# Hybrid attention and MoE block: v and gate of three retention heads, and v of the first head pairs, as products of 512 weight columns

## The chip, the cores and the metric

The kernel is one program on one NeuronCore of a Trainium2 chip. The metric is the device time of one execution in microseconds, as the median of several executions on the same chip. All inputs come from HBM, 589.79 MB in one execution, and the output (256 x 2048 float32) goes back to it.

## The reference

One transformer block for 256 tokens of width 2048, float32, batch 1, depth 1. What matters here:

```python
mod = c_act @ w_ada[l] + b_ada[l]                       # 2048 x 12288, one row
h = modulate(rmsnorm(x, norm_mix_w[l]), shift_m, scale_m)
proj = h @ w_in[l]                                      # 256 x 2048 by 2048 x 7168
qa, ka, va, qr, kr, vr, gr = jnp.split(proj, splits, axis=-1)
attn = moba_attention(...)                              # 8 heads of 128
ret = multiscale_retention(...)                         # 4 heads of 256
ret_out = merge_heads(rmsnormed ret) * ret_norm_w[l] * jax.nn.silu(gr)
mix = jnp.concatenate([merge_heads(attn), ret_out], axis=-1) @ w_out[l]
x = x + gate_m * mix
h2 = modulate(rmsnorm(x, norm_ffn_w[l]), shift_f, scale_f)
x = x + gate_f * hier_moe(h2, ...)                      # 32 experts, two for each token
return rmsnorm(x, norm_final_w)
```

Each retention head has q, k, v and gate, 256 columns of `w_in` each. Its answer is the decayed product of q and k, by v, normed, and multiplied by silu(gate).

## The kernel before

The program is written engine by engine; each has its own list of instructions, and semaphores are all that ties them. The order on each engine comes from a loop over steps t that all of them share.

**Quarters.** The product with `w_in` is cut into 28 groups g: twelve for four pairs of attention heads (q, k, v of a pair), then sixteen for four retention heads (q, k, v, gate of a head). Head r has steps 48 + 16r to 63 + 16r: four steps for q, four for k, four for v, four for gate. A group has 256 weight columns, and is cut along the 2048 rows of `w_in` into four quarters of 512 rows; a quarter is a step. Steps 0 to 23 go over the first six groups in an order of their own (`quarter_of`, L78 to L83). Steps 112 to 143 are the product with `w_out`.

**Precision.** Float32 weights are split in two: ScalarE rounds a quarter to `w_hi` (`split_hi`, L1227 to L1233), VectorE subtracts to `w_lo` (`split_lo`, L1471 to L1475), and TensorE adds three products, hi by hi, hi by lo and lo by hi. q and k come out transposed, with the weights as the stationary side (`transposed_quarter`, L841; 24 products of 256 moving columns a quarter). v and gate come out with tokens on partitions, so that the weights are the moving side (`row_quarter`, L855 to L865; 24 products of 256 moving columns). `out_quarter` (L867) moves 512 columns, in 12 products a quarter.

**Buffers.** `w_hi` and `w_lo` hold four quarters. `split_hi(t)` waits until TensorE has used quarter t - 4 (`split_used`), `split_lo(t)` waits for `split_hi(t)`, and TensorE's quarter t waits for `w_lo_ready`. A semaphore in TensorE's quarter says at its last product that it is used.

**Transfers.** A unit u of `w_in` is four quarters (2 MB, four transfers, L553); a unit of `w_out` is one transfer of 2 MB (L560). With each unit goes one piece of `w_ada` (2 MB, L527). They share a ring of four slots and one queue, SP's, in the order w u, ada u - 4 (`transfer_order`, L54). The w of unit u takes the slot of unit u - 2, and so waits for `w_lo_ready` of step 4u - 5; the `w_ada` piece waits for VectorE's sums of the same step (`ada_done`).

**VectorE's list.** In each step from 20 to 143 it does `split_lo(t)`, then one sum over a quarter of a `w_ada` piece (`ada_part(t - 16)`, L1527), then what attention, retention or the router want in that step. The piece of unit u is first used in step 4u (L1517 waits for it). Step 62 makes `mix_lo` for the first half of the mix (L1560), step 96 the router's scaled weights (L1635 to L1642), step 121 `mix_lo` for the second half, without which TensorE can't do step 120.

**Retention.** Of head r: TensorE's scores after quarter 8 of the head (L919, L921), VectorE's decay in step 12 (L1569), the product with v after quarter 12 (L926 to L928, called PV below), ScalarE's squares and root in the next head's steps 1 and 2 (L1303, L1307), VectorE's norm in step 3 (L1584, L1586) and product with the gate in step 4 (L1591), TensorE's transposes after the next head's quarter 2 (L932), and VectorE's copy to `mixT` in step 6 (L1595).

**After it.** From step 144 on, TensorE and VectorE make the routing, and then loop over experts, whose 12 MB of weights each come through the same queue (L617, L621).

```python
            def split_hi(t):

                u, qr = t // 4, t % 4
                if qr == 0 or u < G_IN:
                    await_w(act, u, qr)
                wait(act, split_used, t - 3)
                nc.scalar.copy(split_part(w_hi, t), quarter(t)).then_inc(w_hi_ready, 1)
```

## Time and profile before

| | before |
|---|---|
| three runs, us | 1490.59, 1491.5, 1496.14 |
| median, us | 1491.5 |
| profiled execution, us | 1490.99 |
| its span, us | 1489.2 |
| busy share of the span: PE, VectorE, ScalarE | 75%, 49%, 17% |
| mean DMA rate, share of time at which it moves | 396 GB/s |
| granted TensorE clock, mean | 0.891 |

The profiled execution has a span of 1489.2 us from first to last instruction, and 1.8 us around it. Times inside the trace count from the span's start. Steps 12 to 111 run from 118 to 435 us, the product with `w_out` to about 545 us, and the rest is the routing and the experts.

### The profile page before, as it was taken

What the parts mean: (1) busy time and instruction counts of PE and PEld (TensorE: products, weight loads), DVE (VectorE), ACT (ScalarE), POOL (GpSimd) and SP (SyncE); (2) the same over time, 40 slices, a digit from 0 to 9 for tenths busy, and PEclk for the clock granted to TensorE, in tenths of its full rate; (3) what the DMA queues carried; (4) which work ended last, traced back from release to release, by engine and by line L of the source; (5) the groups of instructions that cost most, each with busy time, mean ns of one, the idle gap of its engine ahead of it and who ended that gap; (6) DMA issues with size and microseconds to landing.
All of it is one profiled execution on the core that took longest, in us unless ns stands there. A gap on an engine that the chain in (4) does not pass through costs nothing.

```text
span 1489.2 us, 24308 instructions
## 1 busy us (share of the span) xinstructions
PE 1118.8 (75%) x10158; PEld 724.1 (49%) x10158; DVE 735.4 (49%) x1129; ACT 259.5 (17%) x419; POOL 14.6 (1%) x35
## 2 busy tenths in 40 slices
PE   5999999999999998666566656665665666566655
PEld 2569999999997883222222222322232222232222
DVE  1318887878988955633323322332333233223335
ACT  2315544544443430000000000000000000000002
POOL 2000001000000000000000000000000000000000
PEclk9999999999999999778888878887888788878888
DMA  9999998999999998999999999999999999999996
GB/s 365 401 405 381 329 330 320 323 349 339 343 384 355 373 386 346 428 429 429 427 429 429 428 428 428 428 430 429 428 427 428 429 429 429 429 428 427 427 427 263
DMA packets 113758, 589.79 MB, mean 396 GB/s; under 512 B 8596, under 2 KB 54676, under 8 KB 80168
## 3 DMA queue, kind: packets, MB, share of 16 engines
q1 hardware_dynamic: 112104, 585.51, 96.7%
q10 hardware_dynamic: 1600, 3.51, 0.6%
q8 instruction: 41, 0.67, 0.2%
q14 instruction: 13, 0.11, 0.0%
HBM read 586.58 MB, written 2.41 MB: 396 GB/s over the span
## 4 chain that ended last, share of the span: by engine, by line
DMA 52%; PE 43%; SPq 2%; DVE 1%; issue 1%; ACT 1%; DVEq 0%; ACTq 0%
DMA ring<-in_w 46%; PE bank L1065 12%; PE bank L852 11%; PE bank L863 9%; DMA ring<-in_w_ada 6%; PE bank L874 4%; PE bank L761 1%; SPq L617 1%; PE bank L745 1%; PE bank L959 0%; PE bank L795 0%; SPq L641 0%; PE bank L1106 0%; SPq L520 0%; PE bank L1078 0%
## 5 line engine op out<-in xcount | busy, mean ns | idle before, releaser
L1065 PE MATMUL bank<-ring,c_route 128*32 128x256 f32 x3968 | 311.0, 483 | 226.6 <-DMA ring<-in_w 215.6
L1868 DVE TENSOR_TENSOR xs<-xs,bank 128x512 f32<-128x512 f32 x248 | 153.8, 682 | 429.9 <-PE bank L1164 429.9
L1065 PEld LDWEIGHTS bank<-ring,c_route 128*32 128x32 f32 x3968 | 161.2, 138 | 399.2 <-issue 358.8
L1474 DVE TENSOR_TENSOR w_lo<-ring,w_hi 128x1024 fp32r<-128x1024 f32 x136 | 166.1, 1223 | 86.3 <-ACT w_hi L1233 85.7
L1233 ACT CAST w_hi<-ring 128x1024 fp32r<-128x1024 f32 x136 | 142.3, 1049 | 234.4 <-PE bank L852 100.2
L1527 DVE SCALAR_TENSOR_TENSOR ring<-ring,c_act 128x1024 f32<-128x1024 f32 x120 | 153.6, 1280 | 9.0 <-DMA ring<-in_w_ada 9.0
L1402 ACT ACTIVATE buf_a<-bank 64x256 f32<-64x256 f32 x32 | 12.1, 377 | 836.1 <-PE bank L1065 810.8
L852 PE MATMUL bank<-h_hi,w_hi 128*128 128x256 f32 x512 | 147.0, 287 | 0.0
L852 PE MATMUL bank<-h_hi,w_lo 128*128 128x256 f32 x512 | 144.8, 283 | 0.0
L852 PE MATMUL bank<-h_lo,w_hi 128*128 128x256 f32 x512 | 144.8, 283 | 0.0
L1164 PE MATMUL bank<-buf_a 32*128 32x512 f32 x496 | 74.1, 668 | 83.1 <-DVE xs L1868 77.8
L1106 PE MATMUL bank<-ring,buf_a 128*32 128x512 f32 x992 | 115.9, 596 | 16.9 <-issue 12.1
L863 PE MATMUL bank<-w_hi,h_hi 128*128 128x256 f32 x384 | 111.2, 290 | 0.0
L863 PE MATMUL bank<-w_hi,h_lo 128*128 128x256 f32 x384 | 109.3, 285 | 0.0
L863 PE MATMUL bank<-w_lo,h_hi 128*128 128x256 f32 x384 | 109.3, 285 | 0.0
L852 PEld LDWEIGHTS bank<-h_hi,w_hi 128*128 128x128 f32 x512 | 98.2, 192 | 6.2 <-issue 6.1
L852 PEld LDWEIGHTS bank<-h_lo,w_hi 128*128 128x128 f32 x512 | 98.2, 192 | 0.3 <-issue 0.2
L852 PEld LDWEIGHTS bank<-h_hi,w_lo 128*128 128x128 f32 x512 | 98.2, 192 | 0.0
L1164 PEld LDWEIGHTS bank<-buf_a 32*128 32x128 f32 x496 | 20.0, 189 | 122.0 <-DVE xs L1868 103.9
L863 PEld LDWEIGHTS bank<-w_hi,h_hi 128*128 128x128 f32 x384 | 74.4, 194 | 1.8 <-issue 1.7
L863 PEld LDWEIGHTS bank<-w_hi,h_lo 128*128 128x128 f32 x384 | 74.3, 194 | 0.2
L863 PEld LDWEIGHTS bank<-w_lo,h_hi 128*128 128x128 f32 x384 | 74.3, 193 | 0.0
(291 smaller groups left out, 1024.7 us busy)
## 6 DMA issues: line engine op xcount, KB each, us to landing
ring<-in_w SPq DMA_DIRECT2D x186, 2048.0 KB, 22.7
ring<-in_w_ada SPq DMA_DIRECT2D x32, 2048.0 KB, 12.4
ring<-in_w_in SPq DMA_DIRECT2D x88, 512.0 KB, 6.3
ring<-in_w_ada SPq DMA_DIRECT2D x32, 1024.0 KB, 17.3
ring<-in_w_out SPq DMA_DIRECT2D x8, 2048.0 KB, 9.5
ring<-in_w_in SPq DMA_DIRECT2D x8, 1024.0 KB, 17.3
buf_g<-in_w_in SPq DMA_DIRECT2D x4, 1024.0 KB, 17.1
buf_g<-in_w SPq DMA_DIRECT2D x2, 2048.0 KB, 13.4
```

The source lines that it names most:

```text
L617: sp.dma_start(slot_512(j), w13_v[m][:, e, 8 * hf:8 * hf + 8, :].rearrange("p o k n -> p (o k) n")).then_inc(moe_in[j], 16)
L745: mm(bank[:, 0:P], ones[:], ident[:], start=True, stop=True)
L852: last = mm(pair[h], W[pw][:, qr, col:col + P], H[ph][:, 4 * kb + k, :], start=first, stop=end)
L863: last = mm(pair[b], H[ph][:, 4 * kb + k, b * P:(b + 1) * P], W[pw][:, qr, k * CW:(k + 1) * CW], start=first, stop=end)
L874: last = mm(pair[b][:, :], mix[ph][:, 8 * hf + 2 * qr + k, b * P:(b + 1) * P], W[pw][:, qr, k * 512:(k + 1) * 512], start=(hf, qr, k, pw, ...
L1065: last = mm(h_ps[g:g + CAP, 0:DE // 2], xe[:, 8 * hf + k, :], w[m][:, k, f * (DE // 2):(f + 1) * (DE // 2)], start=hf == 0 and k == 0, sto ...
L1106: last = mm(y_ps[CAP * q:CAP * (q + 1), :], ggT[:, 2 * k + hf, :], w[:, k, q * 512:(q + 1) * 512], start=hf == 0 and k == 0, stop=hf == 1 ...
L1164: last = mm(add_ps[q][:, :], comb[rows, b * P:(b + 1) * P], yg[rows, :], start=True, stop=True)
L1233: nc.scalar.copy(split_part(w_hi, t), quarter(t)).then_inc(w_hi_ready, 1)
L1474: v.tensor_tensor(split_part(w_lo, t), quarter(t), split_part(w_hi, t), ALU.subtract).then_inc(w_lo_ready, 1)
L1527: v.scalar_tensor_tensor(out=sum_, in0=slot_2048(n)[:, kk, cols], scalar=c_act[:, k:k + 1], in1=sum_, op0=ALU.mult, op1=ALU.add).then_inc( ...
L1868: last = v.tensor_tensor(piece, piece, add_ps[(2 * j + half) % 4][:, :], ALU.add)
```

## The change

v and gate of heads 0, 1 and 2 are computed together. Both have the same stationary side (the tokens), so one product moves 512 weight columns, 256 of v and 256 of gate, into the two halves of one PSUM bank. For that, steps 8 to 15 of such a head take the quarters of v and gate in turn (v 0, gate 0, v 1, gate 1, and so on), and each even step does both quarters, in 24 products of 512 columns, where there were 48 of 256. It waits for the weights of both, and says at its end that both are used. The same is done in steps 8, 20 and 22 for v of the first two attention pairs, whose quarters already lay side by side.

Since v is complete four steps later, PV moves from step 12 to step 18 (after the next head's quarter 2), the squares, root, norm, gate product, transposes and the copy to `mixT` each move by six steps, for heads 0 to 2. Head 3 stays as it was. The PSUM banks of the groups are dealt out anew (`bank_pair`, `bank_column`), and the waits for a free bank with them (`banks_free`).

```diff
@@ def quarter_of(t):
+    r, i = divmod(t - 12 * PAIRS, 16)
+    if 0 <= r < RHEADS - 1 and i >= 8:
+        return 3 * PAIRS + 4 * r + 2 + i % 2, (i - 8) // 2
     return divmod(t, 4)
...
+def both_rows(t):
+
+    if t in (8, 20, 22):
+        return True
+    r, i = divmod(t - 12 * PAIRS, 16)
+    return 0 <= r < RHEADS - 1 and i in (8, 10, 12, 14)
+
+
+def retention_at(t, when, later=6):
+
+    return [r for r in range(RHEADS) if t == 12 * PAIRS + 16 * r + when + (later if r < RHEADS - 1 else 0)]
...
+            def both_row_quarters(t):
+
+                (g, kb), qr = quarter_of(t), t % 4
+                for b in range(NB):
+                    out_ = (group_ps[g % 3] if g < EARLY else group_ps[bank_pair(g)])[b]
+                    for k in range(4):
+                        for pw, ph in PARTS:
+                            last = mm(out_[:, :].rearrange("p (s n) -> p s n", s=2),
+                                      H[ph][:, 4 * kb + k, b * P:(b + 1) * P], W[pw][:, qr:qr + 2, k * CW:(k + 1) * CW],
+                                      start=(kb, k, pw, ph) == (0, 0, 0, 0) and g >= EARLY, stop=(kb, k, pw) == (3, 3, 1))
+                last.then_inc(split_used, 2)
...
@@ TensorE's retention_work(t)
-                if at_ == 12:
+                for r in retention_at(t, 12):
                     pe.wait_ge(decayed, r + 1)
-                    pe.wait_ge(p_out, 2 * g + 6)
+                    pe.wait_ge(p_out, 2 * (3 * PAIRS + 4 * r) + 6)
+                    wait(pe, ret_y, r)
...
-                if at_ == 2 and r > 0:
-                    pe.wait_ge(ret_y, r)
+                for r in retention_at(t, 18):
+                    pe.wait_ge(ret_y, r + 1)
...
@@ TensorE's loop over steps
             for t in range(QT):
-                pe.wait_ge(w_lo_ready, t + 1)
+                paired = both_rows(t)
+                if t == 0 or not both_rows(t - 1):
+                    pe.wait_ge(w_lo_ready, t + 1 + paired)
...
+                if paired:
+                    both_row_quarters(t)
+                elif t > 0 and both_rows(t - 1):
+                    pass
```

**TensorE, end of the head's step 8, before.** `bank` is PSUM, L863 is `row_quarter`, L919 and L921 are the scores of q and k.

```order
L863 MATMUL bank<-w_lo,h_hi 128x256
L919 MATMUL bank<-buf_g 128x256 [waits mix_act,p_out]
L919 MATMUL bank<-buf_g 128x256
L921 MATMUL bank<-buf_g 128x128 x2
L863 MATMUL bank<-w_hi,h_hi 128x256 [waits w_lo_ready]
```

**The same place in the change.** L910 is `both_row_quarters`, L965 and L967 are the scores.

```order
L910 MATMUL bank<-w_lo,h_hi 128x512
L965 MATMUL bank<-buf_g 128x256 [waits mix_act,p_out]
L965 MATMUL bank<-buf_g 128x256
L967 MATMUL bank<-buf_g 128x128 x2
L910 MATMUL bank<-w_hi,h_hi 128x512 [waits w_lo_ready]
```

The products are twice as wide, TensorE's list is 360 rows shorter (2915 against 3275), and the scores now stand after two quarters where they stood after one.

**VectorE, head 3, steps 103 to 106, before.** L1474 is `split_lo`, L1527 the sum over a quarter of a `w_ada` piece; a wait for `arrived` is one for a piece to land, here step 104's.

```order
L1474 TENSOR_TENSOR w_lo<-ring,w_hi 128x1024 [waits w_hi_ready]
L1527 SCALAR_TENSOR_TENSOR ring<-ring,c_act 128x1024 [waits ada_done,arrived1]
L1474 TENSOR_TENSOR w_lo<-ring,w_hi 128x1024 [waits w_hi_ready]
L1527 SCALAR_TENSOR_TENSOR ring<-ring,c_act 128x1024 [waits ada_done]
L1474 TENSOR_TENSOR w_lo<-ring,w_hi 128x1024 [waits w_hi_ready]
```

**The same place in the change,** from step 103's `ms` on (L1642). L1539 is `split_lo`, L1592 the sum, L1645 and L1648 are head 2's norm, L1653 its product with the gate.

```order
L1642 TENSOR_SCALAR ms<-sumsq 128x2 [waits ret_sq]
L1539 TENSOR_TENSOR w_lo<-ring,w_hi 128x1024 [waits w_hi_ready]
L1592 SCALAR_TENSOR_TENSOR ring<-ring,c_act 128x1024 [waits ada_done,arrived1]
L1539 TENSOR_TENSOR w_lo<-ring,w_hi 128x1024 [waits w_hi_ready]
L1592 SCALAR_TENSOR_TENSOR ring<-ring,c_act 128x1024 [waits ada_done]
L1645 RECIPROCAL rinv<-rt 128x2 [waits ret_rt]
L1648 TENSOR_SCALAR buf_g<-bank,rinv 128x256 [waits ret_turned,dve_step]
L1648 TENSOR_SCALAR buf_g<-bank,rinv 128x256
L1539 TENSOR_TENSOR w_lo<-ring,w_hi 128x1024 [waits w_hi_ready,dve_step]
L1592 SCALAR_TENSOR_TENSOR ring<-ring,c_act 128x1024 [waits ada_done]
L1653 TENSOR_TENSOR buf_g<-buf_g 128x512 [waits p_out]
```

Head 2's norm and gate product stood in steps 99 and 100, and now stand in 105 and 106, behind step 104's wait for a piece to land.

## Rows read from the trace of the kernel before

**Rows 1.** The page, chain that ended last, shares of the span

```profile
DMA 52%; PE 43%; SPq 2%; DVE 1%; issue 1%; ACT 1%; DVEq 0%; ACTq 0%
```

**Rows 2.** Stretches: start:end, length, busy us of PE, PEld, DVE, ACT, POOL, clock, DMA share, GB/s

```profile
424.00:428.00 4.00, 4.00 (x31) 3.84 (x30) 3.54 (x4) 1.31 (x2) 0.00 (x0) 1.00 0.62 206
428.00:463.00 35.00, 33.11 (x170) 26.97 (x168) 25.36 (x27) 17.20 (x21) 0.00 (x0) 1.00 1.03 405
```

**Rows 3.** Chain of waits in order of time: start us, us, what

```profile
376.35 0.43 PE bank L926 x2
...
386.28 8.64 PE bank L852 x72
...
413.94 8.65 PE bank L863 x72
...
426.20 31.76 DMA ring<-in_w_ada x2
...
460.41 1.20 DVE ring L1527
461.60 2.21 DVE mix_lo L1560
...
506.57 8.21 PE bank L874 x36
```

**Rows 4.** Waits of PE between 370 and 560 us

```profile
PE bank L874 <- DVE mix_lo L1560: 2.8, 1, 2.8
```

**Rows 5.** ScalarE in order of time: start us, us, line, what [idle before <-releaser]

```profile
455.74 1.99 ACT L1233 CAST w_hi<-ring 128x1024 fp32r<-128x1024 f32 x2
```

**Rows 6.** VectorE in order of time, splitting and summing

```profile
423.75 1.23 DVE L1474 TENSOR_TENSOR w_lo<-ring,w_hi 128x1024 fp32r<-128x1024 f32 x1 [0.45 <-ACT w_hi L1233]
424.89 1.28 DVE L1527 SCALAR_TENSOR_TENSOR ring<-ring,c_act 128x1024 f32<-128x1024 f32 x1
```

**Rows 7.** VectorE in order of time, sums that waited for a piece to land

```profile
305.52 1.28 DVE L1527 SCALAR_TENSOR_TENSOR ring<-ring,c_act 128x1024 f32<-128x1024 f32 x1 [1.41 <-DMA ring<-in_w_ada]
...
316.98 1.28 DVE L1527 SCALAR_TENSOR_TENSOR ring<-ring,c_act 128x1024 f32<-128x1024 f32 x1 [1.35 <-DMA ring<-in_w_ada]
...
403.98 1.28 DVE L1527 SCALAR_TENSOR_TENSOR ring<-ring,c_act 128x1024 f32<-128x1024 f32 x1 [0.46 <-DMA ring<-in_w_ada]
```

**Rows 8.** VectorE in order of time, the router's and retention's extra work

```profile
379.87 0.17 DVE L1635 TENSOR_TENSOR shift<-mod_raw,b_col 128x16 f32<-128x16 f32 x1
...
382.95 1.23 DVE L1474 TENSOR_TENSOR w_lo<-ring,w_hi 128x1024 fp32r<-128x1024 f32 x1
...
390.01 0.17 DVE L1584 RECIPROCAL rinv<-rt 128x2 f32<-128x2 f32 x1
...
391.13 1.22 DVE L1474 TENSOR_TENSOR w_lo<-ring,w_hi 128x1024 fp32r<-128x1024 f32 x1
...
393.46 0.69 DVE L1591 TENSOR_TENSOR buf_g<-buf_g 128x512 f32<-128x512 f32 x1
...
398.73 0.87 DVE L1595 TENSOR_SCALAR buf_b<-bank,ret_w 128x256 f32<-128x256 f32 x2
...
417.96 0.62 DVE L1569 TENSOR_TENSOR buf_g<-bank,buf_g 128x256 f32<-128x256 f32 x2
```

**Rows 9.** SP's queue in order of time, first issue of a unit

```profile
375.90 2.56 SPq L553 DMA_DIRECT2D ring<-in_w_in  x4
...
388.94 2.56 SPq L553 DMA_DIRECT2D ring<-in_w_in  x4
...
412.18 0.37 SPq L560 DMA_DIRECT2D ring<-in_w_out  x1
...
425.01 0.37 SPq L560 DMA_DIRECT2D ring<-in_w_out  x1
```

**Rows 10.** Chain of waits around the first attention pair

```profile
154.59 1.05 ACT w_hi L1233
...
164.48 0.88 PE bank L898 x6
```

More of the change, by code:

```diff
@@ L82, in quarter_of, with bank_pair, bank_column @@
         return i // 4 + 3 * (i % 2), 2 * half + i // 2 % 2
+    r, i = divmod(t - 12 * PAIRS, 16)
+    if 0 <= r < RHEADS - 1 and i >= 8:
+        return 3 * PAIRS + 4 * r + 2 + i % 2, (i - 8) // 2
     return divmod(t, 4)
 def last_quarter(g):
-    return 2 * EARLY + 4 * (g % 3) + 3 if g < EARLY else 4 * g + 3
+    if g < EARLY:
+        return 2 * EARLY + 4 * (g % 3) + 3
+    r, m = divmod(g - 3 * PAIRS, 4)
+    if 0 <= r < RHEADS - 1 and m == 2:
+        return 4 * g + 7
+    return 4 * g + 3
+def both_rows(t):
[5 more added lines that the diff above has]
+    return [r for r in range(RHEADS) if t == 12 * PAIRS + 16 * r + when + (later if r < RHEADS - 1 else 0)]
+def bank_pair(g):
+    r, m = divmod(g - 3 * PAIRS, 4)
+    if r < 0:
+        return g % 2
+    return (3 * r + (min(m, 2) if r < RHEADS - 1 else m)) % 2
+def bank_column(g):
+    r, m = divmod(g - 3 * PAIRS, 4)
+    return CW if 0 <= r < RHEADS - 1 and m == 3 else 0
 SCORE_AT = (21, 29, 37, 45)
@@ L833, in accumulators @@
                     return [bank[:, c0:c0 + CW] for bank in group_ps[g % 3]]
-                return [bank[:, 0:CW] for bank in group_ps[g % 2]]
+                c0 = bank_column(g)
+                return [bank[:, c0:c0 + CW] for bank in group_ps[bank_pair(g)]]
             def first_and_last(g, kb, k, pw, ph):
@@ L961, in logits_block, with banks_free @@
                 last.then_inc(logits_ps, 1)
+            def banks_free(t):
+                if t % 4 or t < 4 * EARLY:
+                    return
+                if t < 12 * PAIRS:
+                    pe.wait_ge(p_out, 2 * (t // 4 - 1) if t >= 4 * EARLY + 8 else 4 * (t // 4 - 5))
+                elif t < W_C + 8:
+                    r, i = divmod(t - 12 * PAIRS, 16)
+                    g = 3 * PAIRS + 4 * r
+                    if i == 0:
+                        pe.wait_ge(p_out, 2 * (g - (2 if 0 < r < RHEADS else 1)))
+                    elif i == 4 and r < RHEADS:
+                        pe.wait_ge(p_out, 2 * g)
+                    elif i == 4:
+                        pe.wait_ge(p_out, 2 * g)
+                    elif i == 8 or r == RHEADS - 1:
+                        pe.wait_ge(p_out, 2 * (g + i // 4 - 1))
             for t in range(QT):
-                pe.wait_ge(w_lo_ready, t + 1)
+                paired = both_rows(t)
+                if t == 0 or not both_rows(t - 1):
+                    pe.wait_ge(w_lo_ready, t + 1 + paired)
                 g = t // 4
-                if g in (6, 7) and t % 4 == 0:
-                    pe.wait_ge(p_out, 4 * (g - 5))
-                if t % 4 == 0 and g >= 8 and g < G_IN + 2:
-                    pe.wait_ge(p_out, 2 * (g - 1))
+                banks_free(t)
                 if t == W_C:
@@ L975, in _ @@
                     pe.wait_ge(x1_piece, NB if t == W_C + 16 else 2 * NB)
+                by_columns = quarter_of(t)[0] % 3 < 2 if g < 3 * PAIRS else (quarter_of(t)[0] - 3 * PAIRS) % 4 < 2
+                if paired:
+                    both_row_quarters(t)
+                elif t > 0 and both_rows(t - 1):
+                    pass
+                elif g < G_IN:
+                    (transposed_quarter if by_columns else row_quarter)(t)
+                else:
+                    out_quarter(t)
                 if g < 3 * PAIRS:
-                    (transposed_quarter if quarter_of(t)[0] % 3 < 2 else row_quarter)(t)
                     if t in START_AT:
@@ L982, in _ @@
                         to_columns(1).then_inc(cols_made, 1)
-                elif g < G_IN:
-                    (transposed_quarter if (g - 3 * PAIRS) % 4 < 2 else row_quarter)(t)
-                else:
-                    out_quarter(t)
                 attention_work(t)
@@ L1262, in group_out @@
                 else:
-                    pair = [bank[:, 0:CW] for bank in group_ps[g % 2]]
+                    pair = [bank[:, bank_column(g):bank_column(g) + CW] for bank in group_ps[bank_pair(g)]]
                 gated_ = g >= 3 * PAIRS and (g - 3 * PAIRS) % 4 == 3
@@ L1295, in retention_work @@
             def retention_work(t):
[L1297 to L1300 removed]
+                for r in retention_at(t, 17):
                     act.wait_ge(ret_pv, r + 1)
@@ L1304, in retention_work @@
                                              accum_out=sumsq[:, b, 0:1]).then_inc(ret_sq, 1)
-                if at_ == 2:
+                for r in retention_at(t, 18):
                     act.wait_ge(ret_ms, r + 1)
@@ L1563, in retention_scores @@
             def retention_scores(t):
-                r, at_ = divmod(t - 12 * PAIRS, 16)
-                if at_ == 12:
+                for r in retention_at(t, 12, 0):
                     dve.wait_ge(ret_scored, r + 1)
+                    wait(dve, ret_pv, r)
                     for at2, n in ((0, T), (T, P)):
```

33 lines of the change are left out of this document (12 added, 21 removed).

## Prediction

> **What bounds the kernel now.** I read the page's chain of what ended last first, then that chain in order of time over the `w_in` stage, then who waited for whom, and last the single instructions of VectorE and SP's queue. The page gives DMA half of the chain and TensorE most of the rest [rows 1]. The two halves are two stages. In the later one the experts' weights stream and nothing else counts; the change touches nothing there, so that stage can only start earlier or later. Before it, TensorE's quarters stand one behind another through heads 0 to 3: three quarters in 8.64 us, 72 products, 120 ns each [rows 3]. So a product saved there seems a gain. But the chain leaves TensorE at 422.59: it goes over ScalarE and VectorE into two transfers of 31.76 us, then sum, `mix_lo`, and back to TensorE [rows 3]. TensorE has waited 2.8 us there [rows 4]. From 428 to 463 the DMA share is 1.03: full. Just before, from 424 to 428, it is 0.62 [rows 2]: the queue had run empty, and what ended that was the issue at 425.01 [rows 9]. The time of the whole kernel therefore hangs on when that unit (29) is issued, more than on when TensorE gets through its quarters. The issue waits for `split_lo(111)`.
>
> **What the wider products save.** A double quarter is 24 products of 512 columns where there were 48 of 256. The only 512-column products with the same operands in SBUF and the same clock are `out_quarter`'s: 36 in 8.21 us, 228 ns each [rows 3]. 48 x 120 ns is 5.76 us, 24 x 228 ns is 5.48 us: 0.28 us saved. Twelve of these in heads 0 to 2 save 3.3 us, the three early ones 0.8 us, 4.1 us in all. Their moving operand lies in two pieces of 256 columns, which `out_quarter`'s doesn't, and no row shows that. From below the pair costs 5.48 us, as the nearest row; from above I take 5.76 us, as much as the two halves apart, and no gain: the pieces are each what L863 moves already. I take 5.48.
> The row says that a product of 256 costs 120 ns and one of 512 costs 228, so 12 ns are saved for each product spared. The Trainium skill (TensorE: Matmul & The Clock Gate, section Back-to-back issue gap) states N / 2.4 + 2.5 ns for a gap at full clock, by which only 2.5 ns would be spared, 0.9 us in all instead of 4.1; by that rule the time would come out some 3 us later than by the rows, and the trace has 120 and 228 ns where the rule has 109 and 216.
>
> **What the coarser grain costs the weights.** Four quarters fit in `w_hi` and `w_lo`. Before, quarter t's end let quarter t + 4 be split, needed 8.6 us later. Now the end of a pair lets two be split, and they are needed one pair, 5.48 us, later. From a pair's end to the first `split_lo` is 1.16 us (422.59 to 423.75) [rows 3, 6], the next thing starts 1.14 us after, the sum takes 1.20 [rows 3, 6], the second `split_lo` 1.23: 4.7 us. The end in the trace lies 0.16 us behind the next product's start, so there are 5.3 us for it. That holds, with 0.6 us over. In step 12 VectorE does head r - 1's copy (0.87 us [rows 8]) and head r's decay besides, together about 1.3 us, but TensorE then has 1.76 us of scores and transposes to do as well. In head 0 it doesn't hold: step 62 makes `mix_lo`, 2.21 us [rows 3], between the two splits. 4.7 + 2.2 + 0.1 - 5.3 is 1.7 us of wait for TensorE, once.
>
> **The early three.** Step 8 comes where TensorE had nothing to wait for: 0.28 us gained. Steps 20 and 22 lead into the first attention pair. There the chain is ScalarE's: from the cast of step 27 at 154.59 over the exponentials and VectorE's products to the transposes at 164.48 [rows 10]. Before, step 26's cast was done by then; now one pair's end releases both, and two casts in a row take 1.99 us, 0.95 more [rows 5]. 0.95 - 0.56 is 0.4 us later. Together +0.1 us.
>
> **PV and the rest of a head,** six steps later. PV (three times 0.43 us) [rows 3] and the transposes are moved, not added. PV waits for v, copied some 3 us after the head's last pair, and stands 8.6 us behind it: free. ScalarE's two more copies in a row delay a cast that is needed 7 us later: free. No DMA is moved in the program.
> Start of head 3 (W, 386.28 before [rows 3]): +0.1 - 3.3 + 1.7 - 1.3 (head 2's PV now lies behind it) = -2.8 us.
>
> **Head 3: the transfers.** A piece lands some 15.0 us after its unit is issued (388.94 to 403.98), and not less than 11.5 us after the one before (305.52 to 316.98) [rows 7, 9]; three of seven sums that waited for a landing are shown. It is issued at `split_lo(4u - 5)`, and VectorE adds it up in step 4u. Where a piece is late, VectorE stands, does three more steps of 2.34 us, and only then lets the unit after the next be issued: landing + 7.1 + 15.0, 22.1 us for two units, against TensorE's 23 to 24. Lateness goes away by only 1 to 2 us in two units, less what VectorE has to do besides. Now from W, in us:
> - Unit 25 was issued at W - 10.4 [rows 9]. Step 95 is now the second half of a pair, split after the end of the pair 90, 91: W - 6.0. Lands at W + 9.0.
> - Unit 26 was issued at W + 2.7. Step 96's 3.1 us for the router [rows 8] now start later; steps 97 to 99 follow at 2.34 each: W + 7.2, lands at 22.2. Its turn is at 18.
> - VectorE stands in step 104 until 22.2. Steps 105 and 106 have head 2's norm (1.1 us, 390.01 to 391.13) and gate product (0.69) [rows 8] in them: `yy` is ready at 29.9. TensorE wants it for the transposes after quarter 104 and the scores, at 28.5: it waits 1.4 us.
> - Unit 28 is issued at 31.0 instead of 25.9 [rows 9]. Unit 27, issued at 16.7, lands behind 26 at 33.7; step 108 waits for it, and steps 108 to 111 with 1.3 us of scores and copy end at 42.1.
> - Unit 29 was issued at W + 38.7, now at W + 42.2. With W 2.8 us earlier, that is 0.7 us later than before.
> TensorE reaches step 112 at -2.8 + 1.3 + 1.4 = -0.1 us. From there it has 2.8 us over before step 120 [rows 4], and the DMA queue, full from 428 to 458, sets `mix_lo`: +0.7 us. The product with `w_out`, the routing and the experts follow that rigidly.
>
> **The sum:** +0.7 us by this walk, of which I keep +0.5, since each landing is good to half a microsecond. The profiled execution took 1490.99 us (span 1489.2, 1.8 around it); 1491.5 us for this profile. The median of three runs lies 0.5 us above it, so I say 1492.0 us.
>
> **Rivals.**
> 1. The gain arrives. If pieces land 14.0 us after issue instead of 15.0 (and 11.0 apart), step 104 hardly waits, TensorE loses nothing at the transposes, and unit 29 goes out with TensorE's lead. For it: the waits for a landing before were of 0.46 to 1.41 us [rows 7], so one microsecond decides. Against: they fell in every one of the later heads, and the new order bunches the issues. What is left is +0.1 - 3.3 + 1.7 = -1.5 us: 1490; and if `mix_lo` in head 0 is hidden too, -3.2 us: 1488.3.
> 2. The wide products gain nothing (two pieces cost what is spared, 5.76 us a pair): +3.3 in the heads, +0.5: 1495.
> 3. Slower by much: the transfers become the bound. A head now takes 8 x 2.88 + 4 x 5.48 + 3.1 = 48.1 us, 12.0 a unit, against a landing distance of 11.5 at best; issues now come bunched, 10.9 us apart twice a head and 15 once, so the queue idles first and is behind after. If a unit really takes 12.7 us then, twelve units cost 0.7 us more each than TensorE's pace, and each piece that lands late in step 12 of a head stops the second split of a pair and with it TensorE: 8 us, 1500. It decides from about 12.1 us a unit on. For it: the DMA share of 1.03 after 428 [rows 2] shows how near to full the queue can run. Against: 0.62 just before, and the 11.5 us of a landing behind another [rows 7].
> That the change does something else than it says is ruled out by the order: 24 products of 512 columns stand where it says.
>
> **The numbers.** Two runs of this kernel can't be told apart under 0.5%, 7.5 us. Forecast, between 1490.5 and 1493.5: 0.55. Rival 1: 0.25, it ends within 0.5% as well, and even 4.1 us are. Rival 2: 0.12. Rival 3: 0.06, of which 0.04 are over 0.5%. Other things 0.02. The range takes in rival 1 with its best case, 1488.0 rounded, and rival 2, 1495.5. Faster by over 0.5% 0.01, within 0.94, slower 0.05.
>
> **What would show it.** Right: pairs of 5.48 us, 24 products 228 ns apart; one wait of 1.7 us of TensorE for `w_lo` in head 0 and none in the other pairs; TensorE at head 3's start near 383.5; a wait of some 4 us of VectorE for the piece in step 104; a wait of TensorE for `yy` in the transposes there of 1 to 2 us; SP's issue of unit 29 near 425.7; TensorE's wait before `mix_lo` of 3 to 4 us. Wrong: if unit 29 goes out by 423 and the end moves with it (rival 1), if a pair takes 5.7 us (rival 2), or if TensorE waits for `w_lo` in several pairs of heads 1 and 2 (rival 3).

## The result, and the profile after

| | before | after |
|---|---|---|
| median, us (20 runs each, same chip) | 1491.99 | 1496.08 |
| lowest and highest, us | 1489.27 to 1496.14 | 1491.73 to 1501.29 |
| ratio, with 95% interval | | 1.0028 [1.0021, 1.0035] |
| profiled execution, us | 1490.99 | 1496.23 |
| its span, us | 1489.2 | 1493.4 |
| granted TensorE clock, mean | 0.891 | 0.886 |

The change costs 4.1 us, where I had forecast 0.5, and the time lies 0.6 us above the range. It is less than the 0.5% that I had called the bound of what can be told, but twenty runs tell it.

The chain of waits of the change, in order of time (start us, us, what), answers to [rows 3]:

```profile
280.91 5.73 PE bank L910 x24
...
310.96 5.47 PE bank L910 x24
...
399.97 0.54 SPq L588
...
403.92 15.01 DMA ring<-in_w_ada
...
428.57 30.75 DMA ring<-in_w_ada x2
...
462.96 2.21 DVE mix_lo L1625
...
465.31 22.20 PE bank L922 x84
...
487.66 8.30 PE bank L922 x36
```

A pair takes 5.47 us, as forecast. L922 is `out_quarter` in the new numbering, L910 the double quarter. What catches the eye is the last but one line: 84 products of `w_out` take 22.20 us. The kernel before has the same 84 in one line of its chain:

```profile
463.95 19.30 PE bank L874 x84
...
483.40 8.30 PE bank L874 x36
```

The stretches of the kernel before (start:end, length, busy us of PE, PEld, DVE, ACT, POOL, clock, DMA share, GB/s):

```profile
460.00:465.00 5.00, 2.16 (x10) 1.48 (x10) 5.00 (x5) 1.04 (x1) 0.00 (x0) 1.00 1.04 424
465.00:470.00 5.00, 5.00 (x24) 4.14 (x23) 5.00 (x5) 1.36 (x2) 0.00 (x0) 1.00 0.40 127
```

and the same of the change:

```profile
460.00:465.00 5.00, 1.17 (x6) 0.63 (x4) 5.00 (x4) 1.04 (x1) 0.00 (x0) 0.96 1.06 412
465.00:470.00 5.00, 4.69 (x11) 3.75 (x12) 4.83 (x5) 0.00 (x0) 0.00 (x0) 0.50 0.61 234
470.00:475.00 5.00, 5.00 (x20) 3.99 (x20) 3.06 (x4) 2.10 (x2) 0.00 (x0) 0.86 0.98 343
```

From 465 to 470 us TensorE is busy without a gap and finishes 11 products instead of 24: the granted clock is 0.50, the lower level of 1.2 GHz. TensorE had just waited. All waits of TensorE in the change between 115 and 560 us (us in total, times, longest):

```profile
PE bank L922 <- DVE mix_lo L1625: 4.1, 1, 4.1
PE bank L946 <- DVE buf_g L1615: 2.3, 1, 2.3
PE bank L910 <- DVE w_lo L1539: 1.5, 1, 1.5
PE bank L979 <- DVE buf_g L1653: 1.3, 1, 1.3
PE bank L1146 <- DVE buf_a L1788: 1.0, 1, 1.0
PE bank L888 <- DVE h_lo L1563: 0.3, 1, 0.3
```

Before, there were 2.8 us for `mix_lo` [rows 4], 1.3 for the transposes of the first attention pair and the 1.0 of the routing. So four waits of TensorE are new or longer: at 164.9 us (2.29 instead of 1.34), before step 62 at 280.9 (1.55), before step 104's transposes at 413.3 (1.26), and before `mix_lo` (4.14 instead of 2.84). Three of them I had forecast, with about these lengths.

In TensorE's own list the distance from the start of one product to the start of the next shows the clock. The change, in order of time:

```profile
465.31 0.77 PE L922 MATMUL bank<-w_hi,mix_hi 128*128 128x512 f32 x1 [4.14 <-DVE mix_lo L1625]
...
466.31 0.63 PE L922 MATMUL bank<-w_lo,mix_hi 128*128 128x512 f32 x1
466.73 0.63 PE L922 MATMUL bank<-w_hi,mix_hi 128*128 128x512 f32 x1
467.16 0.63 PE L922 MATMUL bank<-w_hi,mix_lo 128*128 128x512 f32 x1
```

They start 0.43 us apart, against 228 ns at full clock [rows 3]. The sum of the two executions is closed by this: `mix_lo` lets TensorE go 1.36 us later (465.31 - 463.95), the 84 products take 2.90 longer, together 4.3 us; the spans differ by 4.2. Behind them these two traces are alike: from the start of the next 36 products to the end of the span are 1005.8 us in both (from 483.40 and from 487.66). That is not so in every trace. From the end of the 84 products to the end of the span are 1005.9 us in these two, and 1005.4 to 1009.4 in the eighteen traces below (the longest is a_router's), and no run here shows why.

Why `mix_lo` came late stands in VectorE's list, sums that waited for a landing, which answers to [rows 7]:

```profile
405.62 1.28 DVE L1592 SCALAR_TENSOR_TENSOR ring<-ring,c_act 128x1024 f32<-128x1024 f32 x1 [2.81 <-DMA ring<-in_w_ada]
...
418.95 1.28 DVE L1592 SCALAR_TENSOR_TENSOR ring<-ring,c_act 128x1024 f32<-128x1024 f32 x1 [2.20 <-DMA ring<-in_w_ada]
```

and in SP's queue, where unit 29 goes out at 427.37 us, 2.4 later than before [rows 9] (`mix_lo` is only 1.4 later, so the transfers make up 1.0 of it):

```profile
427.37 0.37 SPq L595 DMA_DIRECT2D ring<-in_w_out  x1
```

### The profile page after: what moved, and what is told of

The parts are those of the page before. It is cut to its first block, busy times and chain, and to the rows that moved or that the text cites. A ratio compares the mean times of both kernels' runs of the same rounds, so it can differ in the third digit from the quotient of the medians.

```text
span 1493.4 us, 23590 instructions
## 1 busy us (share of the span) xinstructions
PE 1118.1 (75%) x9798; PEld 706.4 (47%) x9798; DVE 733.4 (49%) x1129; ACT 256.4 (17%) x418; POOL 14.4 (1%) x35
## 4 chain that ended last, share of the span: by engine, by line
DMA 50%; PE 39%; DVE 6%; issue 2%; SPq 2%; ACT 1%; DVEq 0%; ACTq 0%
DMA ring<-in_w 43%; PE bank L1133 12%; PE bank L888 9%; DMA ring<-in_w_ada 5%; PE bank L910 5%; PE bank L922 5%; PE bank L899 2%; DMA ring<-in_w_in 1%; DVE w_lo L1539 1%; DVE ring L1592 1%; PE bank L796 1%; SPq L652 1%; PE bank L780 1%; PE bank L1232 1%; DVE xs L1930 1%
## 5 line engine op out<-in xcount | busy, mean ns | idle before, releaser
L1539 DVE TENSOR_TENSOR w_lo<-ring,w_hi 128x1024 fp32r<-128x1024 f32 x136 | 165.8, 1221 | 83.1 <-ACT w_hi L1301 82.7
L1592 DVE SCALAR_TENSOR_TENSOR ring<-ring,c_act 128x1024 f32<-128x1024 f32 x120 | 153.4, 1278 | 15.2 <-DMA ring<-in_w_ada 15.1
L1174 PEld LDWEIGHTS bank<-ring,buf_a 128*32 128x32 f32 x992 | 30.8, 109 | 79.4 <-issue 54.4
L1146 PE MATMUL bank<-buf_b,buf_a 128*32 128x512 f32 x512 | 60.8, 592 | 1.0 <-DVE buf_a L1788 1.0
L922 PE MATMUL bank<-w_hi,mix_hi 128*128 128x512 f32 x128 | 52.3, 409 | 4.1 <-DVE mix_lo L1625 4.1
L1850 DVE TENSOR_TENSOR buf_a<-buf_a,bank 64x256 f32<-64x256 f32 x32 | 13.5, 423 | 79.6 <-ACT buf_a L1467 79.6
L922 PE MATMUL bank<-w_hi,mix_lo 128*128 128x512 f32 x128 | 51.0, 399 | 0.0
L922 PE MATMUL bank<-w_lo,mix_hi 128*128 128x512 f32 x128 | 50.9, 398 | 0.0
## 6 DMA issues: line engine op xcount, KB each, us to landing
ring<-in_w_ada SPq DMA_DIRECT2D x32, 2048.0 KB, 12.6
```

What stands on the lines that cost most here:

```text
L922: last = mm(pair[b][:, :], mix[ph][:, 8 * hf + 2 * qr + k, b * P:(b + 1) * P], W[pw][:, qr, k * 512:(k + 1) * 512], start=(hf, qr, k, pw, ...
L1146: last = mm(gather_ps[CAP * q:CAP * (q + 1), :], picked[:, b, :], xn[:, b, q * 512:(q + 1) * 512], start=b == 0, stop=b == 1)
L1174: last = mm(y_ps[CAP * q:CAP * (q + 1), :], ggT[:, 2 * k + hf, :], w[:, k, q * 512:(q + 1) * 512], start=hf == 0 and k == 0, stop=hf == 1 ...
L1539: v.tensor_tensor(split_part(w_lo, t), quarter(t), split_part(w_hi, t), ALU.subtract).then_inc(w_lo_ready, 1)
L1592: v.scalar_tensor_tensor(out=sum_, in0=slot_2048(n)[:, kk, cols], scalar=c_act[:, k:k + 1], in1=sum_, op0=ALU.mult, op1=ALU.add).then_inc( ...
```

## The experiments

"Zero products" below are products of ones with zeros, added to a bank that is being summed: they change no value and keep TensorE at work. Each kernel was timed in five rounds beside the kernel before, on the same chip. But three chips were used: one for a_zeros to b_router, a second for a_fill to a_comb0, a third for the last three rows. The kernel before had medians of 1491.2 to 1492.4 us in these rounds; the change was not timed again beside them. So kernels of different chips are compared by their ratios, and that they behave alike on the three is taken for granted. The table has the ratio with its interval, the median, and from each profile when the 84 products of `w_out` begin, how long they take, and the granted clock in 465 to 470 us. Traces differ by up to 1.5 us before the heads' pairs can have told (the unit that goes out near 264 us is issued at 263.62 to 265.11 us, and at 266.00 in a_narrow, whose clock had fallen at 165), so a start is good to about a microsecond; where it matters the text says how two traces lie.

| kernel | ratio | median, us | start | 84 take | clock |
|---|---|---|---|---|---|
| before | | 1491.99 | 463.95 | 19.30 | 1.00 |
| the change | 1.0028 [1.0021, 1.0035] | 1496.08 | 465.31 | 22.20 | 0.50 |
| a_zeros | 1.0051 [1.0038, 1.0064] | 1499.35 | 471.08 | 19.07 | 1.00 |
| b_zeros | 1.0056 [1.0043, 1.0069] | 1500.21 | 471.79 | 19.07 | 1.00 |
| a_narrow | 1.0044 [1.0031, 1.0057] | 1498.20 | 469.19 | 20.70 | 0.88 |
| a_no_early | 1.0009 [1.0001, 1.0018] | 1493.61 | 465.61 | 20.92 | 0.66 |
| a_zeros4 | 1.0021 [1.0010, 1.0032] | 1493.89 | 464.92 | 19.07 | 1.00 |
| b_zeros3 | 1.0001 [0.9992, 1.0010] | 1491.90 | 465.50 | 19.18 | 1.00 |
| a_router | 1.0014 [1.0004, 1.0024] | 1494.42 | 463.43 | 20.91 | 0.77 |
| b_router | 1.0016 [1.0006, 1.0026] | 1494.40 | 465.90 | 19.32 | 1.00 |
| a_fill | 1.0009 [0.9999, 1.0019] | 1493.21 | 464.72 | 19.07 | 1.00 |
| b_fill | 0.9996 [0.9985, 1.0007] | 1491.34 | 463.98 | 19.36 | 1.00 |
| a_comb | 0.9988 [0.9978, 0.9999] | 1489.93 | 462.32 | 19.38 | 1.00 |
| b_early | 1.0010 [1.0001, 1.0020] | 1493.88 | 464.70 | 20.92 | 0.67 |
| b_late | 1.0015 [1.0006, 1.0024] | 1494.81 | 466.55 | 20.91 | 0.78 |
| a_fill_router | 1.0007 [0.9997, 1.0016] | 1492.68 | 464.07 | 19.07 | 1.00 |
| a_comb0 | 0.9980 [0.9970, 0.9989] | 1489.05 | 460.31 | 19.32 | 1.00 |
| b_comb0 | 1.0018 [1.0009, 1.0028] | 1494.15 | 464.90 | 19.29 | 1.00 |
| a_mixlo | 1.0002 [0.9993, 1.0011] | 1491.23 | 462.29 | 20.87 | 0.94 |
| a_transfers | 1.0003 [0.9994, 1.0012] | 1492.60 | 463.12 | 21.96 | 0.62 |

### Is it the clock? Filling the wait: a_zeros, b_zeros, a_zeros4, b_zeros3

```diff
                 if t == W_C + 8:
+                    add_zeros(12)
                     pe.wait_ge(mix_lo_ready, 2)
```

a_zeros is the change with this, b_zeros the kernel before.

> The change, with 12 products of zeros (512 columns, added to an open accumulator, so that no number changes) put on TensorE just before its wait for mix_lo at step 120. Theory (clock): the 4.1 us of idle there let TensorE's clock fall to 0.50, and the 84 products behind it took 22.2 us instead of 19.3. With the idle time filled the clock stays at 1.00, the 84 products take 19.3 us again, and the whole run is 2.9 us shorter than the change: ratio to before 1.001 (+1.3 us), against 1.0028. Rival (lateness alone: the transfers set everything behind): the products are as late as before, ratio stays at 1.0028. Third theory (the clock falls anyway by its own rhythm): window 465 to 470 still at 0.50.

> The kernel before with the same 12 products of zeros before its wait for mix_lo. Its idle time there is 2.8 us and its clock stays at 1.00 in the trace, so the clock theory expects no change in this profile: ratio 1.000 within 0.0007. If some executions of the kernel before lose the clock there too (it ranges from 1489 to 1496 us), the median may go down by 0.5 to 1 us and the spread shrink. A clear loss would say that zeros cost something by themselves.

My filler was mis-sized, and both kernels became slower, where I had forecast 1.001 and 1.000. The chain of a_zeros:

```profile
460.77 10.32 PE bank L830 x24
471.08 19.07 PE bank L922 x84
```

Twelve products of plain float32, 512 columns wide, are 24 records and take 10.32 us, 0.86 us each, where the split products beside them take 0.23. `mix_lo` was ready some 7 us before their end (it starts at 461.7 us and takes 2.2). What the pair of runs still showed: behind the filler the 84 products take 19.07 us at clock 1.00 in both kernels. The Trainium skill (FP8 and Floating Point Precision, section TensorE Precision Notes) has true float32 as four passes through the array. This trace agrees: 0.86 us is 3.8 times the 0.23 us of a split product of that size.

a_zeros4 has 4 of them in the change, b_zeros3 has 3 in the kernel before.

> The change with 4 zero products (plain fp32, 128x512; twelve of them took 10.32 us in a_zeros, so 3.4 us) ahead of TensorE's wait for mix_lo of head 3, where the change waits 4.1 us. They fit into the wait and delay nothing. Theory (the clock that falls at that wait costs 2.9 us, beside 1.4 us of a later mix_lo): the clock stays at 1.00 in 465 to 470 us, the 84 products of w_out take 19.1 to 19.3 us instead of 22.2, and the run is 2.9 us shorter than the change: about 1.0010 of the kernel before. Rival (the clock's fall only moves, and is paid elsewhere): the 84 products are quick, and the run stays at about 1.0028.

> The kernel before with 3 zero products (2.6 us) ahead of the same wait, which is 2.8 us there. In the profile of the kernel before the clock did not fall at this wait. Theory: within 0.05% of the kernel before (1.0000); it shows also whether filler as such costs or brings anything. Rival (filler helps the kernel before just as well, since its clock falls in some executions too): 0.998 to 0.999.

In the profile a_zeros4 did what the theory said: clock 1.00, 19.07 us, and a span of 1489.9 us, which is that of the kernel before plus 0.7. But over its eleven runs it gained only 0.0007 on the change, and they spread from 1491.6 to 1498.7 us. b_zeros3 came out even with the kernel before, and its runs lie close together, 1490.6 to 1492.5. So the clock's fall at `mix_lo` was the loss of the one execution that was profiled, and not yet that of the median. The other profiles suggest why. In a_narrow the clock is 0.66 behind the wait for the transposes of step 26, which begin at 165.39 us:

```profile
165.00:170.00 5.00, 4.61 (x28) 4.61 (x29) 5.00 (x7) 0.48 (x1) 0.00 (x0) 0.66 1.05 405
```

and in a_no_early it is low behind the transposes of step 104:

```profile
410.00:415.00 5.00, 2.54 (x17) 2.24 (x17) 4.93 (x8) 1.04 (x1) 0.00 (x0) 0.96 1.01 409
415.00:420.00 5.00, 5.00 (x33) 5.00 (x32) 4.43 (x7) 0.77 (x1) 0.00 (x0) 0.70 0.79 258
```

In both kernels it is below 1.00 behind `mix_lo` as well (0.88 and 0.66). These are single executions of different kernels. I took from them that in each execution the clock falls at another of the waits, which the next runs test.

### All four waits filled: a_fill, b_fill

```diff
+                        if i == 0:
+                            add_zeros(4, group_ps[g % 2][0])
                         pe.wait_ge(probs_ready, i + 1)
...
+                    if r == 2:
+                        add_zeros(2, group_ps[bank_pair(g)][0])
                     pe.wait_ge(ret_y, r + 1)
...
+                if t == 62:
+                    add_zeros(3, group_ps[bank_pair(quarter_of(t - 1)[0])][0])
...
+                    add_zeros(4)
                     pe.wait_ge(mix_lo_ready, 2)
```

With a bank named they are 256 columns wide. b_fill has 2 at the first place and 3 wide ones at the last.

> The change with zero products at each of its four longer waits of TensorE: before the transposes of step 26 (wait 2.29 us at 164.9), before step 62 (1.55 at 280.9), before the transposes of step 104 (1.26 at 413.3) and before mix_lo (4.14 at 465.3): 4, 3 and 2 of 256 columns (about 0.43 us each) and 4 of 512 (about 0.86). Theory (after those waits the clock falls in some executions, at another wait in each, which is where the spread from 1491.7 to 1501.3 comes from): clock 1.00 from 120 to 500 us in the profile, the runs within 3 us of one another, the median 1492.0 to 1493.0 (the 1.4 us of the later mix_lo stay, or up to 2 us), ratio 1.0003 to 1.0012. Rival (the spread has another source): ratio and spread as with a_zeros4, 1.0021 and 7 us.

> The kernel before with the same at its two waits (1.34 us at 164.5: 2 of 256 columns; 2.84 at 463.95: 3 of 512 columns). Theory: as b_zeros3, 0.9995 to 1.0002, with a spread of 2 us; a_fill against b_fill is what the change costs without the clock. Rival: below 0.9990, if the kernel before loses to the clock too in many executions.

The clock and the ratio came as the theory had them: a_fill's clock is 1.00 from 120 to 500 us, and its ratio 1.0009 where the change has 1.0028. The spread did not: its runs lie between 1490.9 and 1495.9, 5 us apart where I had said 3, though closer than the change's 9.6. The lost clock of the change is thus worth about 0.0019, 2.8 us of the 4.1; by the two intervals it may be between 1 and 4.6 us, and the two ratios come from two rounds. What is left of the change against b_fill is 0.0013, 1.9 us, and the intervals of a_fill and b_fill overlap.

### Is a longer wait enough? b_late

The kernel before, with two small products more on VectorE ahead of `mix_lo`'s second half. They work on a buffer that nobody reads any more.

```diff
                 dve.wait_ge(mix_hi_ready, half + 1)
+                if half == 1:
+                    for _ in range(2):
+                        step(v.tensor_tensor(yy, yy, sg, ALU.mult))
```

> The kernel before with two more small products on VectorE (128x512 each, some 0.65 us) ahead of mix_lo's second half, so that TensorE waits about 1.3 us longer there, 4.1 instead of 2.8 us, as in the change. Theory (a longer wait of TensorE costs its own length and, in most executions, the clock after it): 84 products of w_out at a granted clock under 1.00, runs spread over 6 us or more, ratio 1.0015 to 1.0035. Rival (the lost clock of the change has to do with its 512-column pairs or their power): the clock stays 1.00 and the ratio is 1.0005 to 1.0010, the 1.3 us alone.

This is the cleanest of the runs, since nothing of the change is in it. TensorE in order of time:

```profile
466.55 0.47 PE L874 MATMUL bank<-w_hi,mix_hi 128*128 128x512 f32 x1 [3.95 <-DVE mix_lo L1563]
466.86 0.40 PE L874 MATMUL bank<-w_hi,mix_lo 128*128 128x512 f32 x1
...
467.55 0.43 PE L874 MATMUL bank<-w_hi,mix_lo 128*128 128x512 f32 x1
467.77 0.63 PE L874 MATMUL bank<-w_lo,mix_hi 128*128 128x512 f32 x1
```

The wait is 1.1 us longer (3.95 against 2.84), and a microsecond into the products the clock goes: 84 take 20.91 us. So in this execution the longer wait costs 1.6 us of clock besides its own length, with nothing of the change in the kernel. The median's ratio is 1.0015, 2.2 us, twice the added wait, but its interval begins at 1.0006 (0.9 us) and so does not exclude the wait alone. Of the eleven runs ten lie between 1493.8 and 1496.6, so the spread of 6 us that I had expected did not come.

### The early pairs: a_no_early, b_early

```diff
 def both_rows(t):
 
-    if t in (8, 20, 22):
-        return True
```

a_no_early is the change with that; b_early is the kernel before with the pairs of steps 8, 20 and 22, and nothing else of the change.

> The change without the double quarters of steps 8, 20 and 22. I forecast that steps 20 and 22 lose 0.4 us at the first attention pair and step 8 wins 0.28: without them the transposes of the first attention pair start at 164.5 to 164.8 instead of 164.89, and the whole is the same as the change within 0.3 us. If the early pairs cost more than that, the ratio falls below 1.0025.

> The kernel before with the pairs of steps 8, 20 and 22 alone. Theory (they cost what a_no_early gave back: step 26's transposes come 0.4 us later behind a wait of 2.3 instead of 1.3 us, and the clock falls there in some executions): 1.0003 to 1.0015, with a wider spread than the kernel before. Rival (what a_no_early gave back came from an interplay with the heads' pairs alone): 1.0000 to 1.0002.

Taking them out of the change gave 0.0019 back, putting them into the kernel before cost 0.0010, 1.5 us. They were forecast as +0.1 us. In b_early TensorE's wait before the transposes is 2.29 us instead of 1.34, the transposes begin 0.55 us later, the 84 products 0.75 later, and they take 20.92 us. So the pairs save nothing in the end, and lengthen a wait. But the clock of b_early does not fall behind that wait, as my theory had it (it is 1.00 from 160 to 170 us); it falls behind `mix_lo`, after a wait of 3.05 us. And in the profile of a_no_early the 84 products begin at 465.61, no earlier than in the change. How the early pairs cost the 1.5 to 2.8 us of the medians is not shown.

### Width alone: a_narrow

The order, the waits and the shifted steps of the change, with each 512-column product of a double quarter as two of 256 (the first and last of a group stay whole).

```diff
+                            if (kb, k, pw, ph) != (0, 0, 0, 0) and (kb, k, pw) != (3, 3, 1):
+                                for s in range(2):
+                                    last = mm(out_[:, s * CW:(s + 1) * CW], H[ph][:, 4 * kb + k, b * P:(b + 1) * P],
+                                              W[pw][:, qr + s, k * CW:(k + 1) * CW], start=False, stop=False)
+                                continue
```

> The change with its order, waits and later retention steps, but the products of the double quarters in two of 256 columns each instead of one of 512 (but for the one that opens and the ones that close an accumulation). It measures what the width alone is worth: a double quarter of 5.76 us instead of 5.48. My theory (head 3's transfers and waits give part back): start of head 3 some 3.5 us later, of which the slack in head 3 hides little, so the end 3 us later than the change, ratio 1.0048. Rival (TensorE's pace before head 3 doesn't reach the end, since the transfers set it): the same as the change, 1.0028.

A pair in 256 columns takes 5.76 us (in this chain the 48 products from 270.56 us on), as forecast, against the 5.47 of a wide one. The 84 products begin 3.9 us later than in the change, near the 4.1 us that I had put on the width, but not all of that is width: 1.8 us are there by 264 us, behind the clock of 0.66 at 165 us. At the end 0.0016 or 2.4 us are left, and the two intervals overlap. The wide products do save what they should, pair by pair, and the order around them costs more than they bring.

### The router's work: a_router, b_router, a_fill_router

VectorE's step 96 (3.1 us), ScalarE's store at step 98 and load at step 104 go 17 steps later.

```diff
-                if t == 98:
+                if t == 115:
...
-                if t == 104:
+                if t == 121:
...
-                if t == 96:
+                if t == 113:
```

> The change with the router's work (VectorE's step 96, ScalarE's store at step 98 and load at step 104) 17 steps later, so that it no longer lies between the landings of units 26 and 27. Theory (that traffic made the distance between the landings 13.3 us where I had 11.5): the waits of the sums for the transfers at steps 104 and 108 fall by 1.5 to 3 us together, unit 29 is issued 1 to 3 us earlier than 427.4, and mix_lo of head 3 comes about 1.4 us earlier: ratio 1.0000 to 1.0018. Rival (the landings are set by when the stagings come free, not by that traffic): the distance stays 13 us and the ratio 1.0028.

> The kernel before with the same later router's work. Its unit 27 landed 12.8 us after unit 26 and its sum waited 0.46 us at step 104. Theory: 0.9995 to 1.0000, since only about half a microsecond of wait is there to be had, and the later work may collide with the end of head 3. Rival: as much gain as in the change (0.999), which would make it no explanation of the miss.

> a_fill with the router's work 17 steps later (and 3 zero products instead of 4 before mix_lo). Theory (that traffic holds up the landing of unit 27): unit 29 is issued 2 to 3 us earlier than in a_fill, mix_lo comes 1 to 2 us earlier, ratio 0.9995 to 1.0002. Rival (nothing to be had there, the work collides 17 steps later): 1.0009 as a_fill.

In the profiles unit 29 goes out 3.4 us earlier than in the change (424.01 against 427.37) and 2.3 earlier than in a_fill (424.22 against 426.49). In the kernel before it goes out later instead (426.89 against 425.01, in a trace that lies 1.4 later from the start), and the ratio is 1.0016: the work has a new place where it stops TensorE's transposes for 0.97 us. In the median the move brought the change 0.0014 and a_fill only 0.0002, less than my theory had and well inside the intervals. What the router's work costs, and which part of it, is taken up again below.

### Taking it together: a_comb, a_comb0, b_comb0, a_mixlo, a_transfers

`mix_lo` of the first half goes from step 62, between two splits that a pair waits for, to step 65:

```diff
-                if t == 62:
+                if t == 65:
                     mix_split_lo(0)
```

a_comb0 is the change with this, without the early pairs, and with the router's work moved. a_comb has zero products in addition. b_comb0 is the kernel before with the two moves. a_mixlo is a_comb0 with the router's work left where it was, a_transfers that with only ScalarE's store and load moved.

> The change without the pairs of steps 8, 20 and 22, with the low part of the mix's first half at step 65 instead of 62, the router's work 17 steps later, and zero products before step 26's and head 2's transposes (2 of 256 columns each) and before mix_lo (3 of 512). Theory: each of the four mended pieces gives back its share (0.4 to 1 us, up to 1.5 us, 2 us, and the clock), so that the gain of the wide products reaches mix_lo: it comes 1 to 2.5 us before that of the kernel before, ratio 0.9985 to 0.9995. Rival (the transfers bound the heads and a gain turns into a longer wait for them): 1.0000 to 1.0010.

> a_comb without its zero products. Theory: mix_lo at the same place as in a_comb (the 84 products start at 462.3), but its waits of some 2.5 us cost clock in a part of the executions: 0.9990 to 1.0005, with a spread of 5 us or more. Rival (the fillers bring nothing once the waits are short): 0.9988 as a_comb.

> The kernel before with mix_lo's first half at step 65 and the router's work 17 steps later, without any pair. Theory (the two moves take away waits that only the change has): as b_router, 1.0000 to 1.0016, so that a_comb0's gain needs the wide products. Rival (the moves are what is fast): 0.9980 to 0.9990.

> The change without the pairs of steps 8, 20 and 22 and with mix_lo's first half at step 65; the router's work stays at step 96. Theory (head 0 gets back its wait of 1.5 us before step 62, and the landing of unit 27 behind the router's transfers holds up head 3 as before): 84 products of w_out start at 463 to 464.5 us, ratio 0.9990 to 1.0005. Rival (mix_lo's place is all of it): 0.9980 as a_comb0.

> a_mixlo with the router's store and load by ScalarE's queue at steps 115 and 121 instead of 98 and 104, VectorE's part staying at step 96. Theory A (the transfers hold up the landing of units 26 and 27): ratio 0.9980 to 0.9987, as a_comb0, and the 84 products start near 460.3 us. Theory B (VectorE's 3.1 us at step 96 do, by delaying the issues): ratio 1.0000 to 1.0006 as a_mixlo, start near 462.3 us.

a_comb0 beats both kernels: 0.9980 of the kernel before, 3.0 us, and by the ratios 7 us below the change. Its chain:

```profile
457.96 2.21 DVE mix_lo L1623
...
460.31 19.32 PE bank L920 x84
```

`mix_lo` is 3.6 us earlier than in the kernel before [rows 3], and TensorE's wait for it is 1.56 us, after which the clock stays. The fillers, once the waits are short, bring nothing: a_comb is 0.9988, 0.0008 above a_comb0 with overlapping intervals. (In its trace unit 29 goes out 1.0 us later already, 422.46 against 421.47, so that not all of the 2 us between the starts is the filler's doing.) I had expected it the other way round. The moves alone are no gain either: b_comb0 is 1.0018, a little above my 1.0016.

From a_no_early (1.0009) over a_mixlo (1.0002) to a_comb0 (0.9980) the steps are 1 us for `mix_lo`'s place (with overlapping intervals; a_mixlo's 84 products begin at 462.29, earlier than the 463 to 464.5 that I had said) and 3.3 for the router's. And a_transfers (1.0003, timed on the same chip as a_mixlo) says which part of the router's work it is: not the transfers but VectorE's 3.1 us. SP's queue in a_mixlo, unit 26:

```profile
388.34 2.56 SPq L586 DMA_DIRECT2D ring<-in_w_in  x4
```

and in a_comb0:

```profile
386.22 2.56 SPq L586 DMA_DIRECT2D ring<-in_w_in  x4
```

In a_transfers, with VectorE's work in its old place, it is as late as in a_mixlo:

```profile
388.38 2.56 SPq L586 DMA_DIRECT2D ring<-in_w_in  x4
```

VectorE's work at step 96 stands in front of `split_lo(99)`, which lets unit 26 go. In a_mixlo the unit goes out 2.1 us later than in a_comb0, lands later (404.10 against 401.79), unit 29 goes out 2.8 later (424.23 against 421.47), and the 84 products begin 2.0 later and lose 1.55 to the clock. My theory with a_router, that the router's transfers hold up unit 27, has fallen.

## Why the prediction was wrong

**Right.** A pair takes 5.47 us (forecast 5.48). The one wait for `w_lo` before a pair of heads 0 to 2 that counts is the 1.55 us before step 62 (1.7). Head 3 starts at 383.41 (383.5). Unit 26 lands at W + 22.2, as in the walk. TensorE waits 1.26 us at step 104's transposes (1.4), and 4.14 before `mix_lo` (3 to 4). VectorE waits less for the piece in step 104 than forecast, 2.81 us where I had said some 4.

**Mis-sized, in the execution shown: "lands behind 26 at 33.7".** The distance between the landings of units 26 and 27 was 13.3 us where I took 11.5, so that unit 29 went out at 427.37 instead of 425.7, and `mix_lo` came 1.36 us later instead of 0.7. I had the 11.5 from the two landings of an earlier head [rows 7]; for head 3 itself the kernel before has 403.98 [rows 7] and, for the next, 416.76, which is 12.8, and I had not taken it. But the term varies: in a_fill, a_zeros and a_zeros4, which have the change's order up to there (a_fill with its filler), the distance is 13.3, 12.6 and 11.7, and unit 29 goes out at 426.49, 426.27 and 425.72. Over the four executions `mix_lo` starts at 462.2 us in the mean, against 461.6 in the kernel before, b_zeros and b_fill: +0.6, beside the forecast +0.7. (b_zeros3 and b_late are left out, since their traces are 1.2 us later from 264 us on; VectorE's own row of `mix_lo` is taken in all of them.) What makes the distance vary I have not found; the router's transfers are not it (a_mixlo has them, and 11.7).

**The step that failed: "The product with `w_out`, the routing and the experts follow that rigidly".** They did not. I had foreseen TensorE's waits within 0.2 us, and costed each at its length, or at nothing where it ended before the transfers did. But the clock can fall behind a wait. It was seen to do so behind three of the four, in one trace or another (at 165 us in a_narrow, at step 104 in a_no_early, at `mix_lo` in many), and not behind the one before step 62. In the profiled execution that cost 2.9 us at `mix_lo`; over many executions it is about 2.8 us (1.0028 against a_fill's 1.0009). b_late shows it in the kernel before: with 1.1 us more of wait the 84 products take 1.6 us longer in the profile, and the median is 2.2 us longer. The clock stood in the rows I had read, as 1.00 [rows 2], and I never asked what a longer wait would do to it.

**The early three**, at +0.1 us, were mis-sized too: 1.5 us in b_early. The 0.95 us more of wait in front of the transposes is as forecast; that the rest is the same mistake, lost clock, is likely and not shown.

**The rivals.** Rival 1 (the gain arrives) did not hold, but a_comb0 shows that it was near: with VectorE's 3.1 us and the 2.2 us of `mix_lo` moved and without the early pairs it does arrive. Rival 2 (wide products gain nothing) is excluded by the pairs' 5.47 us and a_narrow; that it gave 1495 us, nearest to what came out, was by chance. Rival 3 (the transfers become the bound) is excluded: no pair of heads 1 and 2 waited.

What stays open is the 1.9 us between the medians of a_fill and b_fill. Of the 2.3 us between their profiled executions 0.7 are a later start of the 84 products, which is the forecast term; they themselves are 0.3 shorter, and 1.9 lie behind them, in the stretch that differs from trace to trace (1007.4 against 1005.5 us). Whether the change has a part in that stretch, no run here shows.

## What to carry to other kernels

Price a new or longer wait of TensorE at its length plus what the next products lose if the clock falls, even where the wait itself is hidden behind something later. Look at the granted clock by stretch behind every wait, and in several profiles, since one execution need not lose it where the next does. A gain upstream of a queue arrives only if what stands before the queue's issues moves as well: here 3.1 us of unrelated VectorE work in front of one split decided over 3 us of the end. And the same move (the router's work later) was worth -3.3 us in one order (a_comb0 against a_mixlo) and +2.4 in another (b_router), so test such moves in the order that they are meant for.

## What the runs showed of the hardware

- After a wait of 4.14 us TensorE's clock was 0.50 for the next 5 us, and products of 512 columns were 0.43 us apart. After waits for `mix_lo` of 2.13 (a_router), 2.18 (a_no_early), 2.65 (a_mixlo), 3.05 (b_early), 3.17 (a_transfers), 3.59 (a_narrow) and 3.95 us (b_late) it was below 1.00 too; after 2.84 us in the kernel before, 2.05 in b_comb0, 1.73 in b_router and 1.56 in a_comb0 it was not. A wait of 2.29 us near 165 us was followed by 0.66 in a_narrow, and by 1.00 in the change, a_zeros, a_zeros4, a_router and b_early. So the length of a wait alone does not tell whether the clock falls. The Trainium skill (TensorE: Matmul & The Clock Gate, section Back-to-back issue gap) has N / 1.2 ns between products at the low clock, by which an estimate for 512 columns is 427 ns; the trace agrees.
- A zero product in plain float32, 128x512, took 0.86 us, against 0.23 for the kernel's split products of that size.
- Behind filler on TensorE the clock was 1.00 in every profile. It brought the change 0.0019 in a_fill; b_zeros3 and b_fill came out even with the kernel before, and a_comb is 0.0008 above a_comb0, within the intervals. Where the filler ran on past the wait, in a_zeros and b_zeros, it cost its overrun (1.0051 and 1.0056).
